# Output projection of a hybrid attention and gating layer: all first halves behind attention, in place in their second half's bank

### What is the reference?

```python
h = rms_norm(x, norm_g) * (1.0 + scale) + shift
z = h @ w_in                                     # 1024 -> 3584
a_u, a_v, a_g, b_q, b_k, b_v, b_g = split(z)     # 512 wide each
out_a = chunk_sgu(a_u, a_v, a_g, ...)            # gelu(u) * mixed(gelu(v)) * silu(g)
out_b = neighborhood_attention(q, k, v, ck, cv, rpb) * silu(b_g)   # 8 heads, 8x16 window + 256 context keys
mix = concatenate([out_a, out_b]) @ w_out        # 1024 -> 1024
return x + gate * mix
```

### What does the change do?

All eight first halves of the output now stand behind the last scores, and each accumulates in the bank in which its second half goes on, so that no half is copied or added apart. Every step of attention holds one half column. The weight pieces are spread by the same count. The attention outputs of all four groups are rounded and split behind the loop. The odd numbered pieces that GpSimd splits now end with the half columns.

```diff
-DOUBLE, HELD = 5, 3
-OUTB_AT = (11, 12, 15)
-B_OUT = (3, 4, 5, 7, 6, 0, 1, 2)
+B_OUT = (0, 1, 2, 3, 7, 4, 5, 6)
-PIECES = NPAIR + DOUBLE
+PIECES = 2 * KT
 def pieces_until(u):
-    return max(0, min(2 * (u + 1), u + 1 + DOUBLE, PIECES))
-def step_of(p):
-    return p // 2 if p < 2 * DOUBLE else p - DOUBLE
+    return max(0, min(u + 1, PIECES))
 def columns_at(u, gate):
-    return [c for c in range(GROUPS) if step_of(2 * (c + GROUPS if gate else c) + 1) == u]
+    return [c for c in range(GROUPS) if 2 * (c + GROUPS if gate else c) + 1 == u]
...
             def first_half_of_out(n):
-                held = n >= KT - HELD
-                if held:
+                if B_OUT[n] < B_PT:
                     pe.wait_ge(added, ITEMS)
-                elif n:
-                    pe.wait_ge(half_taken, n)
+                elif B_OUT[n] == B_X:
+                    pe.wait_ge(ga_silued, GROUPS)
+                elif B_OUT[n] == B_O:
+                    pe.wait_ge(outb_made, NG)
                 else:
-                    pe.wait_ge(ga_silued, GROUPS)
+                    pe.wait_ge(p_copied_a, ITEMS)
+                    pe.wait_ge(p_copied_d, ITEMS)
                 pe.wait_ge(*split_count(NIN + n))
-                bank, w = banks[:, B_OUT[n] if held else B_X], w_slot(NIN + n)
+                w = w_slot(NIN + n)
...
                 for p in range(pieces_until(u - 1), pieces_until(u)):
-                    if p < 2 * KT:
-                        piece_of_column(p)
-                    else:
-                        first_half_of_out(p - 2 * KT)
+                    piece_of_column(p)
...
             turn_probs(ITEMS - 1)
-            first_half_of_out(KT - 3)
+            first_half_of_out(0)
             sum_values(NPAIR - 1)
-            first_half_of_out(KT - 2)
-            first_half_of_out(KT - 1)
-            pe.wait_ge(p_copied_a, ITEMS)
-            pe.wait_ge(p_copied_d, ITEMS)
+            for n in range(1, KT):
+                first_half_of_out(n)
             pe.wait_ge(outb_split, NG)
             for n in range(KT):
                 second_half_of_out(n)
...
-                if u in OUTB_AT:
-                    round_outputs(OUTB_AT.index(u))
             for n in range(NPIECE + PIECES + WRING, NIN + KT + HALF):
-                if n == NPIECE + PIECES + WRING + 1:
-                    round_outputs(NG - 1)
                 round_w(n)
+                if n < NPIECE + PIECES + WRING + NG:
+                    round_outputs(n - NPIECE - PIECES - WRING)
...
-                if n < KT - HELD:
-                    add_half(n)
-                    dve.wait_ge(half_added, n + 1)
                 dve.wait_ge(product, n + 1)
                 nc.vector.scalar_tensor_tensor(out=result[n % 4][:], in0=banks[:, B_OUT[n]], scalar=gate_col[:, n:n + 1],
-                                               in1=first_half[:, n] if n < KT - HELD else x_res[:, n], op0=ALU.mult,
-                                               op1=ALU.add).then_inc(result_ready, 1)
+                                               in1=x_res[:, n], op0=ALU.mult, op1=ALU.add).then_inc(result_ready, 1)
```

More of the change, by code:

```diff
@@ L297, in build_program @@
         sem(n) for n in ("recip_made", "p_divided", "outb_made", "outb_rounded", "outb_split"))
-    half_out, half_taken, half_added = sem("half_out"), sem("half_taken"), sem("half_added")
-    product, result_ready = sem("product"), sem("result_ready")
+    half_out, product, result_ready = sem("half_out"), sem("product"), sem("result_ready")
     def w_slot(n):
@@ L969, in first_half_of_out @@
                     at = slice(k * P, (k + 1) * P)
-                    last = three_products(bank, (w[:, 0, at], w[:, 1, at]), (outa(k, 0), outa(k, 1)), k == 0,
-                                          k == HALF - 1 and not held)
+                    last = three_products(banks[:, B_OUT[n]], (w[:, 0, at], w[:, 1, at]), (outa(k, 0), outa(k, 1)),
+                                          k == 0, False)
                 last.then_inc(half_out, 1)
             def second_half_of_out(n):
-                held = n >= KT - HELD
-                if B_OUT[n] == B_X:
-                    pe.wait_ge(half_taken, KT - HELD)
                 pe.wait_ge(*split_count(NIN + KT + n))
-                last = column_products(banks[:, B_OUT[n]], w_slot(NIN + KT + n), 1, not held, True)
+                last = column_products(banks[:, B_OUT[n]], w_slot(NIN + KT + n), 1, False, True)
                 last.then_inc(product, 1)
@@ L1235, in round_outa @@
                 nc.scalar.activation(outa(c, 0), branch[c], ACT.Copy).then_inc(outa_rounded, 1)
-            def take_half(n):
-                act.wait_ge(half_out, n + 1)
-                nc.scalar.activation(first_half[:, n], banks[:, B_X], ACT.Copy).then_inc(half_taken, 1)
             def round_outputs(g):
@@ L1254, in _ @@
                         round_outa(c)
-                n = u - 1 - step_of(2 * KT)
-                if 0 <= n < KT - HELD:
-                    take_half(n)
                 if u:
@@ L1653, in _ @@
                         split_w(NPIECE + p)
-                if u in OUTB_AT:
-                    split_outputs(OUTB_AT.index(u))
                 if 0 < u < NPAIR:
                     invert(2 * u + 1)
-            late = NPIECE + PIECES + WRING
-            split_w(late)
             gate_values(NG - 1)
-            split_outputs(NG - 1)
-            split_w(late + 1)
-            split_w(late + 2)
+            for n in range(NPIECE + PIECES + WRING, NIN + KT + HALF):
+                split_w(n)
+                if n < NPIECE + PIECES + WRING + NG:
+                    split_outputs(n - NPIECE - PIECES - WRING)
             dve.wait_ge(xres_in, 16 * KT // 2)
             dve.wait_ge(gate_summed, 1)
[L1668 to L1672, removed]
             for n in range(KT):
-                if n < KT - HELD:
-                    add_half(n)
-                    dve.wait_ge(half_added, n + 1)
                 dve.wait_ge(product, n + 1)
```

### What does the profiler show before the change?

How to read it: one execution, slowest core, us unless ns; L and a number is a source line. 1 busy time by engine, 2 the same in 40 slices (tenths; PEclk the granted TensorE clock), 3 DMA queues, 4 the chain that set the end, 5 groups by cost and what they waited for, 6 DMA issues and landing times.

```text
span 362.7 us, 6357 instructions; the slowest of 8 cores (361.3 to 362.7 us)
## 1 busy us (share of the span) xinstructions
PE 354.2 (98%) x2326; PEld 288.6 (80%) x2326; DVE 211.3 (58%) x502; ACT 177.8 (49%) x367; POOL 133.8 (37%) x128
## 2 busy tenths in 40 slices
PE   7999999999999999999999999999999989999996
PEld 7886677888888788888888888887787778878884
DVE  1564565586756735378849466333675785653652
ACT  3343234663554424434353666877557567663210
POOL 2100000334201211007149935777599787620000
PEclk9999999999999999999999999999999999999999
DMA  7999876153331181876776435566576756447232
GB/s 188 305 321 302 251 234 202 59 183 88 108 141 54 60 195 40 243 244 177 167 208 155 159 102 107 139 174 141 143 191 147 186 135 154 100 117 233 87 115 87
DMA packets 25551, 58.40 MB, mean 161 GB/s; under 512 B 2978, under 2 KB 7586, under 8 KB 24498
## 3 DMA queue, kind: packets, MB, share of 16 engines
q1 hardware_dynamic: 25522, 58.01, 57.7%
HBM read 53.94 MB, written 4.06 MB: 160 GB/s over the span
## 4 chain that ended last, share of the span: by engine, by line
PE 90%; DMA 7%; DVE 1%; SPq 1%; issue 1%; ACT 0%; DVEq 0%
PE banks L362 24%; PE banks L364 23%; PE banks L363 23%; DMA mod_blocks<-w_mod 7%; PE banks L909 5%; PE banks L872 5%; PE banks L892 3%; PE banks L711 2%; PE banks L670 2%; PE banks L658 1%; PE banks L659 1%; PE banks L853 1%; PE banks L724 1%; SPq L408 1%; DVE scores L1576 0%
## 5 line engine op out<-in xcount | busy, mean ns | idle before, releaser
L1285 DVE TENSOR_TENSOR w_a<-w_raw,w_a 128x512 fp32r<-128x512 f32 x46 | 34.2, 760 | 39.1 <-ACT w_a L1022 39.0
L1022 ACT ACTIVATE w_a<-w_raw 128x512 fp32r<-128x512 f32 x64 | 38.5, 626 | 33.0 <-DMA w_raw<-weights 18.9
L362 PE MATMUL banks<-act_hi,w_a 128*128 128x512 f32 x128 | 51.4, 402 | 0.0
L364 PE MATMUL banks<-act_hi,w_a 128*128 128x512 f32 x128 | 49.9, 390 | 0.0
L363 PE MATMUL banks<-act_lo,w_a 128*128 128x512 f32 x128 | 49.9, 390 | 0.0
L566 POOL TENSOR_TENSOR h_rstd<-h_meansq,minus_half 128x8 f32<-128x8 f32 x14 | 23.9, 1708 | 52.0 <-DVE h_meansq L1331 52.0
L621 POOL TENSOR_SCALAR scores<-scores,rden 128x616 f32<-128x616 f32 (+1 forms) x32 | 27.9, 876 | 31.2 <-DVE rden L1609 31.2
L362 PE MATMUL banks<-w_a,act_hi 128*128 128x512 f32 x96 | 38.4, 400 | 0.0
L1576 DVE CUSTOM_DVE_ANT_0 scores<-banks,bias 128x616 f32<-128x616 f32 (+1 forms) x32 | 27.3, 857 | 19.0 <-PE banks L872 19.0
L363 PE MATMUL banks<-w_a,act_hi 128*128 128x512 f32 x96 | 37.4, 390 | 0.0
L364 PE MATMUL banks<-w_a,act_lo 128*128 128x512 f32 x96 | 37.4, 390 | 0.0
(11 more groups left out here) (143 smaller groups left out, 754.6 us busy)
## 6 DMA issues: line engine op xcount, KB each, us to landing
w_raw<-weights SPq DMA_DIRECT2D x72, 256.0 KB, 4.6
mod_blocks<-w_mod SPq DMA_DIRECT2D x8, 1024.0 KB, 11.8
w_gate<-w_gate SPq DMA_DIRECT2D x8, 512.0 KB, 6.6
bias<-rpb_rows SPq DMA_DIRECT2D x16, 240.0 KB, 3.5
v_win<-v_rows SPq DMA_DIRECT2D x14, 240.0 KB, 5.0
bias<-rpb_rows SPq DMA_DIRECT2D x16, 180.0 KB, 3.3
x_t<-x_rows SPq DMA_DIRECT2D x5, 512.0 KB, 5.8
x_cols<-x_columns SPq DMA_DIRECT2D x5, 512.0 KB, 4.5
```

Source lines behind the costliest of these rows:

```text
L362: nc.tensor.matmul(bank, left[0], right[0], start=first, stop=False)
L364: return nc.tensor.matmul(bank, left[1], right[0], start=False, stop=last)
L1022: nc.scalar.activation(w_slot(n)[:, 0, :], raw[n % RAW][:], ACT.Copy).then_inc(w_hi, 1)
L1285: nc.vector.tensor_tensor(w[:, 1, :], raw[n % RAW][:], w[:, 0, :].bitcast(F32), ALU.subtract).then_inc(w_split, 1)
```

### How fast was the old version?

| what | value |
| --- | --- |
| median time | 364.16 us (lowest 363.88) |
| the profiled execution's own time | 364.47 us |
| its span | 362.7 us (cores 361.3 to 362.7) |
| TensorE busy | 354.2 us, 98% |
| VectorE / ScalarE / GpSimd busy | 211.3 / 177.8 / 133.8 us |
| granted TensorE clock | 0.998 to 1.0 on all cores |
| chain that ended last | TensorE 90%, DMA 7% |

### What was predicted before the run?

TensorE was taken to bound the kernel from attention to the last output product, so only new holes count: 364.2 + 1.5 (step 0) + 0.5 (last gate column) = 366.2 us, 80% range 364.3 to 368.8.

### Faster or slower?

The edit cost 0.86% of the run time.

The changed kernel took 367.06 us (median of five executions, 366.73 to 368.10) beside 364.1 us before: a ratio of 1.0086, 95% interval 1.0075 to 1.0098, so 3.0 us slower, or 0.9%.

What follows compares the result with a forecast made beforehand.

Steps and rivals of the forecast that it cites:

- hole in step 0: Step 0 of attention: TensorE reaches the mix 2.8 us sooner, VectorE's bias additions end at about 221.5; a loss of 1.5 us.
- longer wait at the last gate column: End of attention: TensorE waits for the copy of the probabilities about 1.4 us, 0.5 us more than before.
- Steps 1 to 4: Attention steps that had two half columns: scores, softmax and turning should hide behind one of about 2.9 us, without a hole.
- the removed copies and additions: Five ScalarE copies and five VectorE additions, deleted; they lay off the path and are worth nothing.
- the 16 half products at the end: Behind attention: they follow without a gap, weights one per 2.8 us with four slots, output roundings with some 20 us.
- GELU's table loads: Risk against the forecast: table switches now fall into short steps and could add some us over four steps.

### Why the forecast held, and what it missed

Forecast were 366.2 us, 2.0 us more than before, as the sum of a hole in step 0 (1.5 us) and a longer wait at the last gate column (0.5 us). Measured were 367.06 us, 3.0 us more, inside the range of 364.3 to 368.8. The two terms came out as 1.38 and 0.65 us. The other 1.0 us, mostly clock and time outside the span, stood in no term; the width of the range covered it.

**The main cause.** TensorE works nearly without waits, and the change opened holes in its stream that nothing fills: its waits grew from 1.8 to 3.6 us on every core, the stretch from the first scores of attention to the last matmul of the output from 147.2 to 149.4 us, and the median span of a core that kept its clock from 361.9 to 363.7 us. Most of it, 1.4 us, lies in step 0. With step 0 given back its second half column (so that the last gate column ended a step earlier, and one first half of the output filled step 15), TensorE's waits and the median core were those of the kernel before, 361.9 us. The time of that kernel was 365.1 us, 0.8 over the kernel before: 0.3 us lie outside the span, and the rest, a slower slowest core, is open.

**Step 0: right.** The claim was that TensorE reaches the mix 2.8 us sooner, while VectorE can start the four additions of the mix bias only behind its softmax work, so that 1.5 of 2.9 us comes back (its own figures, 2.9 less 1.3, give 1.6). Measured: 1.38 of 2.73 us. The forecast had one wait, ahead of the first turning; there were two, of 1.13 and 0.88 us, where one of 0.87 us had been, since the mix of the last tile writes to the bank of the first and waits for the first of the four additions, and the turning waits for the last. The timeline of VectorE on core 0 in the changed kernel shows what holds the additions back: not their banks but the engine's own order. They follow the second reciprocal (L1586) without a pause.

```profile
215.51 0.80 DVE L1553 CUSTOM_DVE_ANT_0 scores<-banks,bias 128x616 f32<-128x616 f32 x1
...
216.56 0.16 DVE L1586 RECIPROCAL rden<-den 128x1 f32<-128x1 f32 x1 [0.25 <-ACT scores L1194]
217.35 0.16 DVE L1586 RECIPROCAL rden<-den 128x1 f32<-128x1 f32 x1 [0.62 <-ACT scores L1194]
217.43 2.68 DVE L1540 TENSOR_TENSOR first_half<-banks,bs_bc 128x512 f32<-128x512 f32 x4
```

**The last gate column: right.** About 1.4 us of wait was forecast, against 0.94 before; measured were 1.59, behind the tanh, the gating and the rounding of that column and then the copy of the probabilities, as forecast. With the first half of output 0 ahead of the last turning the wait fell to 0.3 us, and the stretch from the turning before to the last result was 0.8 us shorter. With the holes of step 0 filled by idle matmuls in both kernels, that change of order took the time from 366.5 to 365.7 us.

**Steps 1 to 4, the removed copies and additions, and the 16 half products at the end: right.** None shows a wait of TensorE on any core of the changed kernel in the profiled execution. GELU's table loads, named as a risk in the short steps, cost TensorE nothing there either.

**Missed: what a hole does to the clock.** The sum priced holes by their length. On one core of the profiled execution the granted clock fell behind the holes of step 0 to about 0.57 over 4 us, which is mostly the 1.2 GHz level, and that core lost another 1.46 us. By the mean clocks such a loss hit 12 of 40 core executions, at least one in each execution and not always the same core, and the slowest core sets the time; where in the kernel the other eleven fell is not traced. With nine idle matmuls in the two holes and all else the same, no core lost clock in 32, and the time fell from 367.1 to 366.5 us. With only the order at the end of attention changed, and the holes of step 0 left, 10 of 32 lost it again; with the holes filled and the order changed, none of 32. So about 0.5 us of the 3.0 was clock, by the medians of the times; the slowest core's distance from the cores that kept their clock was 0.5 us before (362.4 less 361.9) and 1.2 us after (364.9 less 363.7), which puts it at 0.7.

The Trainium skill, "TensorE: Matmul & The Clock Gate", section "HAM oscillation — how this bites in real kernels", describes TensorE falling back to the slow clock over a long wait, so that the matmuls behind it start cold; the trace agrees in kind (full clock in the holes, 0.57 behind them), but the waits here, 1.1 and 0.9 us with matmuls between, are shorter than those that the section warns of, and the measurement decides. The same page of the Trainium skill, section "What's actually happening", says that the monitor behind the gate runs free and does not start with the kernel; that would fit the runs, in which identical cores with identical waits differ (0.994 on core 4, 1.0 on cores 0 and 1), but no run here tested it.

**Not foreseen, and open: 0.3 us outside the span.** An execution's own time exceeds the span of its slowest core by 1.8 us before and by 2.1 us in the changed kernel and in every edit of it. No run here shows why. The sum is then 1.8 us on the cores that kept their clock, 0.7 us of a slower slowest core, and 0.3 us outside: 2.8 of 3.0 us. The other 0.2 us is that the kernel before took 364.3 us in the executions from which its spans are taken, and 364.1 beside the changed kernel.

### What carries over to other kernels?

Where one engine hardly ever waits, moving its work between stages is free only as long as every stage keeps enough of it to cover the work of the others; look for the stage with a one-time job (here the mix and its bias) and give that one its cover back, rather than all. Price a new hole in TensorE's stream by its length, and then ask for the clock behind it on each core: with many cores it is enough that one of them is hit. And judge a small gain on one core's stretch before judging the time, since a gain of 0.8 us stayed hidden here until the cores with a lower clock were gone.

### What was not expected of the hardware?

- Two waits of 1.13 and 0.88 us, 1.1 us of small matmuls apart (217.82 to 218.95), were enough for the granted clock to fall on 12 of 40 core executions, though TensorE had worked without a wait from the first 20 us on; and adding matmuls that nobody reads made the kernel 0.5 us faster.
- In the kernel before, one wait of 0.87 us in the same place left every core at 0.998 or more. But it need not be two waits in attention: with step 0's second half column given back one core lost clock near the start, at 17 us, behind a wait of 1.0 us, while a second core with a wait of 0.9 us in the same place kept it.
- The drop came behind the holes and not in them: 1.00 in the stretch that holds the second wait, 0.58 in the next one, where TensorE was busy all the time. The two cores that lost clock in the trace of the changed end order show the same.
